# Attention by pairs of heads, and DeltaNet's 16x16 inverses sent back by two queues before the next gathering

### Which function is being tuned?

```python
# layer 0, per block of 128 queries and per head; chunks of 64 tokens, SEQ = 512
s = (einsum('bqhd,bkhd->bhqk', q_nope, k_nope)          # 128 wide, per head
     + einsum('bqhr,bkr->bhqk', q_rope, k_rope)) * scale # 64 wide, one key for all heads
mask = key_chunk[None, :] <= q_chunk[:, None]
p = softmax(where(mask, s, neg), axis=-1)
o = einsum('bhqk,bkhd->bqhd', p, v)
# layer 1, per chunk of 64 tokens and per head
L = where(strict, einsum('nbhcd,nbhjd->nbhcj', kb, k) * decay, 0.0)
sol = triangular_solve(L + eye(CHUNK), rhs, lower=True, unit_diagonal=True)
```

### Which lines change?

In the attention the order of the items becomes two heads side by side: for each block of queries head 2p, then head 2p+1. TensorE makes both full products first, then both rotary products, whose operands lie on rows 0 to 63 for the even head and 64 to 127 for the odd one. Score banks and `prob` buffers become four, the copy of the transposed probabilities goes from VectorE to ScalarE, and two heads are rounded one after the other. In the DeltaNet, SyncE sends only the blocks of `inv_t`, ahead of the gathering of group 1, and ScalarE sends those of `inv`; a weight load moves from T = 15 to T = 16, and a copy on VectorE becomes an addition to zeros.

```diff
@@ attention
-            items = [(h, b) for h in range(HEADS) for b in range(TT)]
-            score_bank = (bank[0], bank[1], bank[6])
-            TURN_LAG, COPY_LAG, VALUE_LAG = 2, 3, 4
+            items = [(2 * pair + i, b) for pair in range(HEADS // 2) for b in range(TT) for i in range(2)]
+            N, ROUND = len(items), 2 * TT
+            score_bank = (bank[0], bank[1], bank[6], bank[7])
...
+                def scores(pair):
+                    b = items[2 * pair][1]
+                    keys, qs = slice(0, P * (b + 1)), slice(P * b, P * b + P)
+                    both = [(i, items[i][0], score_bank[i % 4][:, keys]) for i in (2 * pair, 2 * pair + 1)]
+                    for i, h, ps in both:
+                        if i >= 4:
+                            pe.wait_ge(exp_done, i - 3)
+                        pe.matmul(ps, q_nope[:, h, qs], k_nope[:, h, keys], start=True, stop=False)
+                    for i, h, ps in both:
+                        r = ROPE * (h % 2)
+                        pe.matmul(ps, q_rope[r:r + ROPE, h // 2, qs], k_rope[r:r + ROPE, keys], start=False,
+                                  stop=True).then_inc(scores_ready, 1)
...
+                for pair in range(N // 2 + 2):
+                    if pair < N // 2:
+                        scores(pair)
+                    for i in (2 * pair - 2, 2 * pair - 1):
+                        if 0 <= i < N:
+                            turn(i)
+                    for i in (2 * pair - 4, 2 * pair - 3):
+                        if 0 <= i:
+                            values(i)
...
+                for i in range(0, N, 2):
+                    if i >= ROUND and i % ROUND == 4:
+                        rest_of_head(2 * (i // ROUND - 1))
+                        rest_of_head(2 * (i // ROUND - 1) + 1)
+                    row_peak(i)
+                    row_peak(i + 1)
+                    divide(i)
+                    divide(i + 1)
...
+                def copy_turned(i):
...
+                    act.activation(prob_t[i % 3][:, cols], bank[2 + i % 2][:, cols], ACT.Copy).then_inc(turned_copied, 1)
...
+                    for j in (i - 3, i - 2) if i % 2 and i > 2 else ():
+                        copy_turned(j)
+                    if i >= ROUND and i % ROUND == 3:
+                        round_head(2 * (i // ROUND - 1))
+                        round_head(2 * (i // ROUND - 1) + 1)
@@ DeltaNet
+            def put_blocks(eng, g, i):
+
+                eng.wait_ge(back_out, 32 * (g + 1))
+                eng.wait_ge(inv_zero, 2 * (g + 1))
+                for b in range(8):
+                    eng.dma_start(diagonal((inv_t, inv)[i], g, b), y_kept[g, i, b].rearrange("n (j i) -> j n i", i=BLOCK)).then_inc(
+                        blocks_back[g], 16)
...
+                        if T in BLOCK_AT:
...
+                        if T in PUT_AT:
+                            g = PUT_AT.index(T)
+                            put_blocks(sp, g, 0)
                         if T in GATHER_AT:
                             g = GATHER_AT.index(T)
...
-                        if T in PUT_AT:
-                            g = PUT_AT.index(T)
-                            sp.wait_ge(back_out, 32 * (g + 1))
-                            sp.wait_ge(inv_zero, 2 * (g + 1))
-                            for b in range(8):
-                                for i, v in enumerate((inv_t, inv)):
-                                    sp.dma_start(diagonal(v, g, b), y_kept[g, i, b].rearrange("n (j i) -> j n i", i=BLOCK)).then_inc(
-                                        blocks_back[g], 16)
-                        if T % 2 and n0 + (T + 3) // 2 < N_GWO:
+
+                        if (T % 2 and T != 15 or T == 16) and n0 + (T + 3) // 2 < N_GWO:
                             n = n0 + (T + 3) // 2
                             load_weights(sp, n + 2, src_of(n + 2))
@@ ScalarE
+                        if T - 1 in PUT_AT:
+                            put_blocks(act, PUT_AT.index(T - 1), 1)
@@ VectorE
-                        step(dve.tensor_copy(square_of(y, 1, 0, 1), square_of(u, 1, 0, 1)))
+                        step(dve.tensor_tensor(square_of(y, 1, 0, 1), square_of(y, 1, 0, 1), square_of(u, 1, 0, 1), ALU.add))
```

More of the change, by code:

```diff
@@ L833, in build @@
         with ExitStack() as st, nc.Block() as block:
-            prob = [sb(st, f"prob{i}", [P, SEQ]) for i in range(3)]
+            prob = [sb(st, f"prob{i}", [P, SEQ]) for i in range(4)]
             prob_t = [sb(st, f"prob_t{i}", [P, SEQ]) for i in range(3)]
@@ L841, in build @@
             valued, o_rounded, o_rest = sem("valued"), sem("o_rounded"), sem("o_rest")
-            items = [(h, b) for h in range(HEADS) for b in range(TT)]
-            N = len(items)
-            score_bank = (bank[0], bank[1], bank[6])
-            TURN_LAG, COPY_LAG, VALUE_LAG = 2, 3, 4
+            items = [(2 * pair + i, b) for pair in range(HEADS // 2) for b in range(TT) for i in range(2)]
+            N, ROUND = len(items), 2 * TT
+            score_bank = (bank[0], bank[1], bank[6], bank[7])
             @block.tensor
             def _(pe):
[L849 to L858, removed]
+                def scores(pair):
[10 more added lines that the diff above has]
+                                  stop=True).then_inc(scores_ready, 1)
                 def turn(i):
@@ L865, in turn @@
                     for j in range(b + 1):
-                        last = pe.transpose(bank[2 + i % 2][:, P * j:P * j + P], prob[i % 3][:, P * j:P * j + P], ident)
+                        last = pe.transpose(bank[2 + i % 2][:, P * j:P * j + P], prob[i % 4][:, P * j:P * j + P], ident)
                     last.then_inc(turned, 1)
@@ L892, in row_peak @@
                     dve.wait_ge(scores_ready, i + 1)
-                    dve.memset(score_bank[i % 3][0:CHUNK, P * b + CHUNK:P * b + P], MASKED).then_inc(hidden, 1)
+                    dve.memset(score_bank[i % 4][0:CHUNK, P * b + CHUNK:P * b + P], MASKED).then_inc(hidden, 1)
                     dve.wait_ge(hidden, i + 1)
-                    dve.reduce_max(s[:, 0:1], score_bank[i % 3][:, 0:P * (b + 1)], AX.X).then_inc(peak, 1)
+                    dve.reduce_max(s[:, 0:1], score_bank[i % 4][:, 0:P * (b + 1)], AX.X).then_inc(peak, 1)
                     dve.wait_ge(peak, i + 1)
@@ L900, in divide @@
                 def divide(i):
-                    s, p = stat[i % 4], prob[i % 3][:, 0:P * (items[i][1] + 1)]
+                    s, p = stat[i % 4], prob[i % 4][:, 0:P * (items[i][1] + 1)]
                     dve.wait_ge(exp_done, i + 1)
@@ L905, in divide @@
                     dve.tensor_scalar(p, p, s[:, 3:4], None, ALU.mult).then_inc(prob_ready, 1)
[L907 to L912, removed]
                 def rest_of_head(h):
@@ L917, in rest_of_head @@
                                       ALU.subtract).then_inc(o_rest, 1)
[L919 to L928, removed]
+                for i in range(0, N, 2):
[6 more added lines that the diff above has]
+                    divide(i + 1)
+                for h in range(HEADS - 2, HEADS):
                     rest_of_head(h)
@@ L933, in round_head @@
                 def round_head(h):
-                    act.wait_ge(valued, TT * (h + 1))
+                    act.wait_ge(valued, ROUND * (h // 2 + 1) - 1 + h % 2)
                     act.activation(o_hi[:, h], bank[4 + h % 2][:], ACT.Copy).then_inc(o_rounded, 1)
+                def copy_turned(i):
+                    cols = slice(0, P * (items[i][1] + 1))
+                    act.wait_ge(turned, i + 1)
+                    if i >= 3:
+                        act.wait_ge(valued, i - 2)
+                    act.activation(prob_t[i % 3][:, cols], bank[2 + i % 2][:, cols], ACT.Copy).then_inc(turned_copied, 1)
                 for i in range(N):
@@ L939, in _ @@
                     act.wait_ge(bias_ready, i + 1)
-                    if i >= 3:
-                        act.wait_ge(turned, i - 2)
-                    act.activation(prob[i % 3][:, 0:P * (b + 1)], score_bank[i % 3][:, 0:P * (b + 1)], ACT.Exp,
+                    if i >= 4:
+                        act.wait_ge(turned, i - 3)
+                    act.activation(prob[i % 4][:, 0:P * (b + 1)], score_bank[i % 4][:, 0:P * (b + 1)], ACT.Exp,
                                    bias=s[:, 1:2], scale=ATT_SCALE, accum_out=s[:, 2:3]).then_inc(exp_done, 1)
-                    if i >= 9 and i % TT == 1:
-                        round_head((i - 9) // TT)
-                for h in range((N - 10) // TT + 1, HEADS):
+                    for j in (i - 3, i - 2) if i % 2 and i > 2 else ():
[3 more added lines that the diff above has]
+                        round_head(2 * (i // ROUND - 1) + 1)
+                for j in (N - 2, N - 1):
+                    copy_turned(j)
+                for h in range(HEADS - 2, HEADS):
                     round_head(h)
@@ L1398, in _ @@
                             sp.dma_start(ke_kept[h], ke[:, h]).then_inc(ke_out, 16)
```

(9 more changed lines are left out.)

### What did one profiled run look like?

How to read it: one execution, slowest core, us unless ns; L and a number is a source line. 1 busy time by engine, 2 the same in 40 slices (tenths; PEclk the granted TensorE clock), 3 DMA queues, 4 the chain that set the end, 5 groups by cost and what they waited for, 6 DMA issues and landing times. The chain is left out here.

```text
span 1468.0 us, 17258 instructions
## 1 busy us (share of the span) xinstructions
PE 1373.8 (94%) x6623; PEld 1112.2 (76%) x6623; DVE 850.9 (58%) x1423; ACT 530.2 (36%) x720; POOL 37.4 (3%) x45
## 2 busy tenths in 40 slices
PE   2988999979999999997999989999979999999998
PEld 2866666768888888886788878888867888888886
DVE  5569677768677686755566745423545333343435
ACT  4523432373132231335667601132355223131332
POOL 0000000000000000000001210002000000000000
PEclk9998999999999999998999969999999999999999
DMA  9545201625555556522323311123112232223221
GB/s 301 145 129 160 91 1 41 218 65 194 192 184 197 171 171 196 176 86 60 138 85 119 103 38 44 62 83 115 58 57 87 91 99 97 86 86 114 86 87 58
DMA packets 153555, 167.85 MB, mean 114 GB/s; under 512 B 22654, under 2 KB 128012, under 8 KB 153228
## 3 DMA queue, kind: packets, MB, share of 16 engines
q1 hardware_dynamic: 153484, 166.89, 35.4%
HBM read 157.96 MB, written 8.91 MB: 114 GB/s over the span
## 5 line engine op out<-in xcount | busy, mean ns | idle before, releaser
L156 DVE TENSOR_TENSOR w_lo<-w_raw,w_hi 128x2048 fp32r<-128x2048 f32 (+1 forms) x97 | 219.0, 2257 | 177.2 <-ACT w_hi L151 177.1
L151 ACT ACTIVATE w_hi<-w_raw 128x2048 fp32r<-128x2048 f32 (+1 forms) x97 | 182.1, 1878 | 275.3 <-PE bank L163 260.6
L161 PE MATMUL bank<-h_hi_mlp,w_lo 128*128 128x512 f32 x512 | 205.0, 400 | 2.8 <-DVE h_lo_mlp L503 2.8
L161 PE MATMUL bank<-w_hi,mlp_u_lo 128*128 128x512 f32 x512 | 204.2, 399 | 0.0
L163 PE MATMUL bank<-w_hi,mlp_u_hi 128*128 128x512 f32 x512 | 203.0, 396 | 0.0
L162 PE MATMUL bank<-w_lo,mlp_u_hi 128*128 128x512 f32 x512 | 202.9, 396 | 0.0
L163 PE MATMUL bank<-h_hi_mlp,w_hi 128*128 128x512 f32 x512 | 202.6, 396 | 0.0
L162 PE MATMUL bank<-h_lo_mlp,w_hi 128*128 128x512 f32 x512 | 202.6, 396 | 0.0
L287 DVE SCALAR_TENSOR_TENSOR ada_acc<-ada_raw,c_act,ada_acc 128x256 f32<-128x256 f32 x280 | 135.8, 485 | 10.0
L1188 ACT ACTIVATE mlp_relu<-bank 128x512 f32<-128x512 f32 x64 | 38.1, 596 | 220.5 <-PE bank L163 220.5
L161 PEld LDWEIGHTS bank<-h_hi_mlp,w_lo 128*128 128x128 f32 x512 | 96.3, 188 | 26.1 <-DVE h_lo_mlp L503 4.0
(11 more groups left out here) (314 smaller groups left out, 1989.8 us busy)
## 6 DMA issues: line engine op xcount, KB each, us to landing
w_raw<-in_ffn_w SPq DMA_DIRECT2D x64, 1024.0 KB, 5.5
ada_raw<-in_ada_w SPq DMA_DIRECT2D x44, 1024.0 KB, 5.4
w_raw<-in_gdn_w_in SPq DMA_DIRECT2D x16, 1024.0 KB, 6.0
w_raw<-in_mla_w_o SPq DMA_DIRECT2D x4, 1024.0 KB, 6.3
w_raw<-in_gdn_w_o SPq DMA_DIRECT2D x4, 1024.0 KB, 5.0
x<-in_x SPq DMA_DIRECT2D x4, 512.0 KB, 5.0
v_tok<-in_ada_w SPq DMA_DIRECT2D x2, 1024.0 KB, 12.7
ada_more<-in_ada_w SPq DMA_DIRECT2D x2, 1024.0 KB, 12.1
```

Of the source, the lines that this page charges most:

```text
L151: act.activation(w_hi[n % 2][:, 0:size[n]], w_raw[n % 2][:, 0:size[n]], ACT.Copy).then_inc(w_hi_ready, 1)
L156: dve.tensor_tensor(w_lo[n % 2][:, 0:size[n]], w_raw[n % 2][:, 0:size[n]], w_hi[n % 2][:, 0:size[n]].bitcast(F32), ALU.subtract).then_inc( ...
L161: pe.matmul(ps, s_lo, m_hi, start=first, stop=False)
```

### How long did it take before?

| | us |
|---|---|
| median of 3 runs | 1469.44 |
| profiled execution, its own time | 1470.07 |
| span in the trace | 1468.0 |
| TensorE matmul busy | 1373.8 (94%) |
| VectorE busy | 850.9 (58%) |
| ScalarE busy | 530.2 (36%) |
| mean granted clock of TensorE | 0.973 |
| attention in the trace | about 168 to 246 |
| last `lt_kept` store of group 1 issued | 835.89 |
| ScalarE's first tap of tile 17 | 839.64 |

### What happened to the run time?

Faster: a run takes 1.1% less time than it did.

| | before | after |
|---|---|---|
| median of 4 runs, us | 1469.35 (1466.85 to 1477.45) | 1454.05 (1447.93 to 1456.27) |
| ratio | | 0.9887, 95% interval 0.9848 to 0.9926 |
| profiled execution, its own time | 1470.07 | 1455.54 |
| span | 1468.0 | 1453.8 |
| ScalarE busy | 530.2 | 541.6 |

What follows compares the result with a forecast made beforehand. TensorE was taken to bound the kernel at both places, save one DeltaNet hole. 1469.4 less 14 (DeltaNet) and 4 (attention) gave about 1451.5 us, range 1443 to 1464.

Steps and rivals of the forecast that it cites:

- 14 us from the DeltaNet: DeltaNet block: TensorE's hole and the low clock together cost 16.3 us; about 2 taken back for VectorE's masking, 14 saved.
- 4 from the attention: Attention: 6 to 8 us saved on rotary products over four pairs of heads, about 3 taken back; net 4 saved.
- DeltaNet: sends behind a gathering: DeltaNet block: TensorE idles 6.47 us for sixteen sends behind an unneeded 3.8 us gathering; reordered, all should land by 847.
- DeltaNet: what limits next: DeltaNet block, once the sends land earlier: VectorE's first masking becomes the next limit, about 2 us taken back.
- DeltaNet: the clock comes back: DeltaNet block behind the hole: 19.7 us of work at 1.2 GHz would take some 9.9 us at 2.4 GHz.
- Attention: the rotary products: Attention, two heads' rotary products on separate row halves: three passes instead of four, 1.5 to 2 us saved per pair.
- Attention: what is taken back: Attention: waits for ScalarE, holding exponentials and copies, and a longer tail rounding two heads together take back about 3 us.

### Why the total was right and its two parts were not

The prediction was 14 us from the DeltaNet and 4 from the attention, and the kernel became 15 us faster (1469.35 to 1454.05). That the sum held was luck: two errors of opposite sign nearly cancelled. The main cause of the measured gain is the attention: its stage fell from 77.4 to 65.6 us, 11.8 less, at a granted clock of 1.00 both times, and the DeltaNet's fell by 3.9. The DeltaNet part can give 14 us, but kept only about 4 where the clock fell again.

How much of its worth the DeltaNet part shows also depends on the kernel before. In a second session the kernel before had a median of 1476.6 us, the attention part alone 1464.5 and the whole change 1452.4: 24 us, 12.1 from each part. With the old DeltaNet the stretch at half clock lasted 24 us in a trace of the first session and 34 in one of the second, so that there was more to take away.

**DeltaNet: sends behind a gathering.** The prediction read that TensorE idled 6.47 us until the last 16x16 block landed, and that the sixteen sends need not wait for the gathering. Right: the sends now start at 824.4, and TensorE no longer waits for them. (The forecast was 836; the 12 us between are the shorter attention, which brings the whole DeltaNet forward.)

**DeltaNet: what limits next.** The prediction named VectorE's first masking and took back 2 us. Right in place and size: TensorE waits 1.65 us for it in one trace of the kernel after and 1.3 in the other.

**DeltaNet: the clock comes back.** This is the step that failed in most executions. The prediction priced the rest of the wait as its own length, and took for granted that so short a wait leaves the clock at 2.4 GHz. In the first trace of the kernel after, the granted clock fell to 0.5 after that wait and 20.4 us of work ran at 1.2 GHz, which costs 10.2 us (half of 20.4). In the second trace of the same kernel it did not fall, and that execution took 1444.57 us. Of nine executions two took 1444.6 and 1447.9 us (mean granted clocks 0.980 and 0.977), and the other seven 1452.3 to 1456.3 (0.970 to 0.973); only two of the nine have a trace, so for the others the fall is read from their times. That the wait is the cause is shown by taking it away: with one part of VectorE's block inversion placed behind the masking, TensorE had no wait there, the clock stayed, and all four executions took 1443.2 to 1444.5 us. The short wait thus costs 8 to 10 us in the medians (1452.39 and 1454.05 beside 1443.97). With the DeltaNet part alone and the old attention, a wait of 1.5 us left the clock alone, and eight of ten executions gave the whole 14 us (median 1455.2 beside 1469.8). The length of the wait does not decide it: over five traces the clock fell after 1.4, 1.65 and 1.9 us and stayed after 1.3 and 1.5. What does decide it, and why the wait is harmless more often with the old attention, is open.

**Attention: the rotary products.** The prediction expected three passes for two heads in place of four (each product is two passes), and about 1.5 to 2 us per two heads, with half of the changes between full and half rows in that sum. Too little, and this is the term that was mis-sized: the products on rows 0 to 63 and 64 to 127 run fully side by side, so that four passes take the time of two. At 512 columns the four matmuls of two heads take 1.06 us where the two of one head took 1.06 before, and 1.91 when both heads use the same rows. The Trainium skill says under "TensorE: Matmul & The Clock Gate", Part 3: Packing small matmuls — row/col tiling, that where a matmul leaves part of the array idle, several can be given tile positions of their own and run at the same time. The trace agrees, for fp32 products of 64 rows too (1.06 us against 1.91).

**Attention: what else it is made of.** Per two heads TensorE's time fell from 18.3 to 15.5 us. With both heads' rotary products on the same rows, it was 16.7. So the new order with ScalarE's copies gives 1.6 of the 2.8, and the overlap 1.2. Nearly all of the 1.6 stands in the score products themselves: those of two heads, over the four block sizes, took about 11.2 us one head after the other, 9.8 grouped as two full and two rotary products on the same rows, and 7.7 with the overlap. The overlap thus shortens them by 2.1 us, but 0.90 us in each round is lost to a new wait for ScalarE's copies, which is absent without the overlap. Over the stage the overlap is worth 4.1 us of 11.8. With the copies put back on VectorE the stage took 71.1 us, 5.4 more, of which about 1.7 came from a low clock behind a last wait of 2.57 us: the prediction had counted ScalarE's copies only as a cost. The two figures aren't to be added: each was taken with the other in place, and how long TensorE waits depends on both.

**Attention: what is taken back.** The prediction took 3 us for waits and the tail. The trace shows four waits for ScalarE's copies, three of 0.90 and one of 1.77 us, 4.5 in all; the kernel before had three waits for the copies too, 2.1 us in all, so that the net is 2.4 us. A longer tail does not show: outside its four rounds the stage takes 3.7 us, and 4.3 outside its eight heads before. The sum taken back was about right, and all of it was waits.

### What carries over to other kernels?

A hole on TensorE has two prices, its own length and the clock that may fall behind it, and a short rest of it (here 1.4 to 1.9 us) can still cost the second one in full; so when a change closes a hole, look for what ends last next and close that too, before the change is judged. Products that use half of the rows are worth placing side by side on both halves, but the gain arrives only as far as the engines that feed the next step keep up. When a kernel's times come in clusters, judge a part by its stage in the trace and compare the length of the low-clock stretch before comparing totals.

### What did the runs show that was not expected?

- The granted clock fell to 0.5 after waits of 1.4, 1.65 and 1.9 us in three traces, and stayed at 1.00 after 1.3 and 1.5 us in two others in the same place.
- The stretch at 0.5 had very different lengths: none, about 10 (twice), 20, 24 and 34 us in this place of the DeltaNet. TensorE was busy in it throughout once the wait was over.
- Two heads' rotary products on the two row halves took the time of one head's (1.06 us at 512 columns).
- The kernel before, unchanged, had a median of 1469.8 us (15 runs) on one occasion and 1476.6 (7 runs) on another, with mean granted clocks from 0.966 to 0.975. The executions above 1474 us were at 0.970 or less.
